# An encoder layer with mixture of experts: the final norm is moved into the last expert, and the last expert's rows are finished on chip

**Trace summary.** One profiled execution on the slowest core, in us unless ns is written; L12 is line 12 of the kernel. 1 busy time (PEld: TensorE's weight loads), 2 busy tenths in 40 slices (PEclk: granted clock), 3 DMA queues, 4 the chain that ended last, 5 costly groups with the idle time before them and its releaser, 6 DMA issues.

```text
span 2645.9 us, 46472 instructions
## 1 busy us (share of the span) xinstructions
PE 2466.8 (93%) x18269; PEld 1904.4 (72%) x18269; DVE 1653.1 (62%) x1448; ACT 1355.8 (51%) x1466; POOL 269.8 (10%) x191
## 2 busy tenths in 40 slices
PE   5999879519999999999999999999999999999994
PEld 4888768417777777777777777777777777777772
DVE  4334443577666766666666666676767666766663
ACT  5222322116555655565655556565556555655553
POOL 0010110010102020202020202020111102020000
PEclk8999889759999999999999999999999999999997
DMA  3110323607888888889897989798888888888875
GB/s 116 40 40 17 110 99 114 229 22 255 282 270 296 289 289 294 271 286 287 286 291 275 285 292 286 280 285 291 285 288 289 285 273 294 290 288 296 255 286 178
DMA packets 460730, 627.25 MB, mean 237 GB/s; under 512 B 21392, under 2 KB 400528, under 8 KB 460304
## 3 DMA queue, kind: packets, MB, share of 16 engines
q1 hardware_dynamic: 452176, 598.88, 67.1%
q0 software_dynamic: 8384, 25.71, 3.8%
HBM read 598.31 MB, written 26.21 MB: 236 GB/s over the span
## 4 chain that ended last, share of the span: by engine, by line
PE 91%; DVE 5%; DMA 1%; ACT 1%; issue 1%; SPq 0%; POOL 0%; POOLq 0%; ACTq 0%; DVEq 0%
PE ps L292 21%; PE ps L293 20%; PE ps L294 20%; PE ps L1191 12%; PE ps L1013 9%; PE ps L1203 6%; PE ps L1165 1%; DVE idx L902 1%; DVE A L904 1%; DVE vals L900 1%; PE ps L1124 1%; PE ps L1152 1%; DMA wo_raw<-in_w_out_dram 1%; DVE fo L991 0%; DVE wof_l L804 0%
## 5 line engine op out<-in xcount | busy, mean ns | idle before, releaser
L930 DVE TENSOR_TENSOR spl_l<-raw,spl_h 128x2048 fp32r<-128x2048 f32 x528 | 1210.1, 2292 | 651.3 <-ACT spl_h L630 645.7
L630 ACT ACTIVATE spl_h<-raw 128x2048 fp32r<-128x2048 f32 x528 | 1010.6, 1914 | 556.8 <-PE ps L294 556.8
L292 PE MATMUL ps<-spl_h,xT 128*128 128x512 f32 x1408 | 559.3, 397 | 5.6 <-DVE spl_l L930 5.6
L294 PE MATMUL ps<-spl_h,xT 128*128 128x512 f32 x1408 | 549.7, 390 | 0.0
L293 PE MATMUL ps<-spl_l,xT 128*128 128x512 f32 x1408 | 549.2, 390 | 0.0
L292 PEld LDWEIGHTS ps<-spl_h,xT 128*128 128x128 f32 x1408 | 264.5, 188 | 97.3 <-issue 38.7
L1191 PE MATMUL ps<-raw,xTs 128*32 128x256 f32 (+1 forms) x6144 | 324.1, 363 | 0.0
L294 PEld LDWEIGHTS ps<-spl_h,xT 128*128 128x128 f32 x1408 | 264.6, 188 | 55.9
L293 PEld LDWEIGHTS ps<-spl_l,xT 128*128 128x128 f32 x1408 | 264.8, 188 | 52.4
L292 PE MATMUL ps<-spl_h,g 128*128 128x512 f32 x704 | 281.8, 400 | 0.0
L293 PE MATMUL ps<-spl_l,g 128*128 128x512 f32 x704 | 275.3, 391 | 0.0
(11 more groups left out here) (188 smaller groups left out, 2157.1 us busy)
## 6 DMA issues: line engine op xcount, KB each, us to landing
raw<-in_w_up_dram SPq DMA_DIRECT2D x352, 512.0 KB, 6.1
raw<-in_w_gate_dram SPq DMA_DIRECT2D x352, 512.0 KB, 7.2
raw<-in_w_down_dram SPq DMA_DIRECT2D x176, 1024.0 KB, 8.6
win_raw<-in_w_in_dram SPq DMA_DIRECT2D x16, 512.0 KB, 3.9
xt<-in_x_dram SPq DMA_DIRECT2D x10, 512.0 KB, 8.6
xr<-in_x_dram SPq DMA_DIRECT2D x10, 512.0 KB, 4.0
acc_dram<-xr SPq DMA_DIRECT2D x10, 512.0 KB, 2.6
xn_dram<-xn SPq DMA_DIRECT2D x10, 512.0 KB, 2.9
```

Source lines behind the costliest of these rows:

```text
L292: eng.matmul(o, a_h, b_h, start=first, stop=False, skip_group_check=True)
L294: return eng.matmul(o, a_l, b_h, start=False, stop=last, skip_group_check=True)
L630: act.activation(spl_h[:, i % SPL, :], raw[:, i % RAW, :], ACT.Copy).then_inc(sh_ok, 1)
L930: dve.tensor_tensor(spl_l[:, i % SPL, :], raw[:, i % RAW, :], spl_h[:, i % SPL, :].bitcast(F32), ALU.subtract).then_inc(sl_ok, 1)
```

**Timings so far.**

| what | us |
|---|---|
| median time of three runs | 2646.32 |
| profiled execution, its own time | 2647.69 |
| its span | 2645.9 |
| TensorE busy, share of the span | 2466.8, 93% |
| VectorE, ScalarE busy | 1653.1, 1355.8 |
| ten reads of `acc` at the end, median from issue to landing | 8.4 |
| ten stores of `out`, median from issue to landing | 7.5 |

**Reference program.**

```python
def rmsnorm(x, g):
    var = jnp.mean(x * x, axis=-1, keepdims=True)
    return x * lax.rsqrt(var + EPS) * g

# 16 experts; cap = 128 rows of the large group, 32 of the small one
gates, idx = lax.top_k(aff.T, cap)
xe = jnp.take(xt, idx, axis=0)
a = jnp.einsum("ecd,edf->ecf", xe, w_gate)
b = jnp.einsum("ecd,edf->ecf", xe, w_up)
ye = jnp.einsum("ecf,efd->ecd", jax.nn.silu(a) * b, w_down) * gates[..., None]
x = x + jnp.zeros_like(xt).at[idx.reshape(-1)].add(ye.reshape(-1, d))
return rmsnorm(x, norm_final)
```

**Modification.** The reads of `acc` begin in the last expert once the small group's gate and up blocks are through and the scatters of experts 0 to 14 have landed. They go through four buffers: a tile is read, squared and rooted on ScalarE, scaled in place on VectorE, stored to `out`, and the buffer is read into again when the store has landed. `NORMS` says behind which unit of the last expert each tile's norm stands. The last expert's results are no longer added to `acc`: GpSimd gathers the 160 old rows from it (`accP`, `accS`), VectorE adds them to the gated results, they are normed, and an indirect DMA writes them over the stored rows of `out`. For the small group a matmul with a 0/1 table (`same`, built ahead of expert 0) sums the squares of a row's four parts. The gains of the norm are read in expert 0.

```diff
+FX = 4
+NORMS = {2 * NC + 2: (0,), 2 * NC + 3: (1,), 2 * NC + 4: (2,), 2 * NC + 5: (3,), 2 * NC + 6: (4,), 2 * NC + 7: (5,),
+         2 * NC + 8: (6, 7), 2 * NC + 9: (8, 9)}
 # SyncE
-            sp.wait_ge(pe_unit, E * UNITS)
-            sp.wait_ge(pe_s, E * BLOCKS)
-            sp.dma_start(gfin[:, :], norm_final.partition_broadcast(P)).then_inc(gfin_in, 16)
-            sp.wait_ge(added[0], 16 * E)
-            sp.wait_ge(added[1], 16 * E)
+            sp.wait_ge(pe_s, (E - 1) * BLOCKS + BATCHES)
+            sp.wait_ge(added[0], 16 * (E - 1))
+            sp.wait_ge(added[1], 16 * (E - 1))
+            for t in range(FX):
+                sp.dma_start(fx[t][:, :], acc_t[t]).then_inc(f_in[t], 16)
             for t in range(TILES):
-                sp.dma_start(fx[:, t, :], acc_t[t]).then_inc(f_in[t], 16)
-            for t in range(TILES):
+                s = t % FX
                 sp.wait_ge(fo_ok, t + 1)
-                sp.dma_start(out_t[t], fo[:, t, :]).then_inc(f_out, 16)
-            sp.wait_ge(f_out, 16 * TILES)
+                sp.dma_start(out_t[t], fx[s][:, :]).then_inc(f_out[s], 16)
+                if t + FX < TILES:
+                    sp.wait_ge(f_out[s], 16 * (t // FX + 1))
+                    sp.dma_start(fx[s][:, :], acc_t[t + FX]).then_inc(f_in[s], 16)
+            sp.wait_ge(z_out[0], 16)
+            sp.wait_ge(z_out[1], 16)
 # GpSimd
-            scatter(E - 1)
+            pool.wait_ge(added[0], (E - 1) * 16)
+            pool.wait_ge(added[1], (E - 1) * 16)
...
+            pool.indirect_dma_start(accP[:, :], None, acc,
+                                    bass.IndirectOffsetOnAxis(sidx[:, 0:1], 0)).then_inc(acc_in[0], 16)
+            pool.indirect_dma_start(accS[:, :], None, acc_q,
+                                    bass.IndirectOffsetOnAxis(sidx[:, 1:2], 0)).then_inc(acc_in[1], 16)
+            for s in range(FX):
+                pool.wait_ge(f_out[s], 16 * len(range(s, TILES, FX)))
+            pool.wait_ge(z_ok[0], 1)
+            pool.indirect_dma_start(out, bass.IndirectOffsetOnAxis(sidx[:, 0:1], 0), yP[:, :], None).then_inc(z_out[0], 16)
+            pool.wait_ge(z_ok[1], 1)
+            pool.indirect_dma_start(out_q, bass.IndirectOffsetOnAxis(sidx[:, 1:2], 0), yS[:, :], None).then_inc(z_out[1], 16)
 # ScalarE: in expert(), behind unit i of the last expert, and behind its end
+            def row_norm(t):
+                act.wait_ge(f_in[t % FX], 16 * (t // FX + 1))
+                act.activation(fsq[:, :], fx[t % FX][:, :], ACT.Square, accum_out=fss[:, t:t + 1]).then_inc(fs_ok, 1)
+                act.wait_ge(fs_ok, t + 1)
+                act.activation(fss[:, TILES + t:TILES + t + 1], fss[:, t:t + 1], ACT.Sqrt, bias=eps[:, 0:1],
+                               scale=1.0 / D).then_inc(frt_ok, 1)
+                    if last:
+                        for t in NORMS.get(i, ()):
+                            row_norm(t)
...
+            act.wait_ge(z_sum[0], 1)
+            act.activation(fsq[:, :], yP[:, :], ACT.Square, accum_out=zss[:, 0:1]).then_inc(z_sq[0], 1)
+            act.wait_ge(z_sq[0], 1)
+            act.activation(zrt[:, 0:1], zss[:, 0:1], ACT.Sqrt, bias=eps[:, 0:1], scale=1.0 / D).then_inc(z_rt[0], 1)
+            act.wait_ge(z_sum[1], 1)
+            act.activation(fsq[:, 0:DQ], yS[:, :], ACT.Square, accum_out=zss[:, 1:2]).then_inc(z_sq[1], 1)
+            act.wait_ge(z_ps, 1)
+            act.activation(zrt[:, 1:2], bank(7)[:, 0:1], ACT.Sqrt, bias=eps[:, 0:1], scale=1.0 / D).then_inc(z_rt[1], 1)
 # VectorE: row_scale(t) stands behind unit i of the last expert as row_norm(t) does on ScalarE
+            def row_scale(t):
+                dve.wait_ge(frt_ok, t + 1)
+                dve.reciprocal(frr[:, t:t + 1], fss[:, TILES + t:TILES + t + 1]).then_inc(fr_ok, 1)
+                dve.wait_ge(fr_ok, t + 1)
+                dve.scalar_tensor_tensor(out=fx[t % FX][:, :], in0=fx[t % FX][:, :], scalar=frr[:, t:t + 1], in1=gfin[:, :],
+                                         op0=ALU.mult, op1=ALU.mult).then_inc(fo_ok, 1)
+            for k, (z, ps_, acc_rows) in enumerate(((yP, bank(4, 2), accP), (yS, bank(6)[:, 0:DQ], accS))):
+                if k == 0:
+                    dve.wait_ge(pe_unit, E * UNITS)
+                    dve.wait_ge(cg_ok, E * 4)
+                else:
+                    dve.wait_ge(pe_s, E * BLOCKS)
+                dve.wait_ge(acc_in[k], 16)
+                dve.scalar_tensor_tensor(out=z[:, :], in0=ps_, scalar=cgate[:, k:k + 1], in1=acc_rows[:, :],
+                                         op0=ALU.mult, op1=ALU.add).then_inc(z_sum[k], 1)
+            for k, (z, gain) in enumerate(((yP, gfin), (yS, gfinq))):
+                dve.wait_ge(z_rt[k], 1)
+                dve.reciprocal(zrr[:, k:k + 1], zrt[:, k:k + 1]).then_inc(z_rr[k], 1)
+                dve.wait_ge(z_rr[k], 1)
+                dve.scalar_tensor_tensor(out=z[:, :], in0=z[:, :], scalar=zrr[:, k:k + 1], in1=gain[:, :],
+                                         op0=ALU.mult, op1=ALU.mult).then_inc(z_ok[k], 1)
 # TensorE
+            pe.wait_ge(same_ok, 2 * QS - 2)
+            pe.wait_ge(z_sq[1], 1)
+            pe.matmul(bank(7)[:, 0:1], same[:, :], zss[:, 1:2], start=True, stop=True).then_inc(z_ps, 1)
```

More of the change, by code:

```diff
@@ L66, in build @@
     out_t = out.rearrange("(t p) d -> t p d", p=P)
+    out_q = out.rearrange("t (q d) -> (t q) d", q=QS)
     win_v = w_in[0].rearrange("(k p) e -> p k e", p=P)
@@ L153, in build @@
         pvs = at("pvs", 114 * KB + 512, [P, P])
[L155 to L158, removed]
+        fx = [at(f"fx{n}", o * KB, [P, D]) for n, o in enumerate((76, 80, 86, 90))]
+        accP = at("accP", 99 * KB, [P, D])
+        accS = at("accS", 103 * KB, [P, DQ])
+        gfin = at("gfin", 104 * KB, [P, D])
+        gfinq = at("gfinq", 108 * KB, [P, DQ])
+        same = at("same", 109 * KB, [P, P])
+        fsq = at("fsq", 110 * KB, [P, D])
         M0 = 116 * KB + 256
@@ L182, in build @@
         frr = at("frr", M0 + 320, [P, TILES])
+        zss = at("zss", M0 + 448, [P, 2])
+        zrt = at("zrt", M0 + 480, [P, 2])
+        zrr = at("zrr", M0 + 512, [P, 2])
         qidxT = at("qidxT", M0 + 384, [P, E], U32)
@@ L281, in build @@
         lone = sem("lone")
-        f_in = [sem(f"f_in{t}") for t in range(TILES)]
+        f_in = [sem(f"f_in{s}") for s in range(FX)]
+        f_out = [sem(f"f_out{s}") for s in range(FX)]
+        acc_in = [sem(f"acc_in{s}") for s in range(2)]
+        same_ok = sem("same_ok")
+        z_sum = [sem(f"z_sum{s}") for s in range(2)]
+        z_sq = [sem(f"z_sq{s}") for s in range(2)]
+        z_ps = sem("z_ps")
+        z_rt = [sem(f"z_rt{s}") for s in range(2)]
+        z_rr = [sem(f"z_rr{s}") for s in range(2)]
+        z_ok = [sem(f"z_ok{s}") for s in range(2)]
+        z_out = [sem(f"z_out{s}") for s in range(2)]
         gfin_in = sem("gfin_in")
@@ L287, in build @@
         fo_ok = sem("fo_ok")
-        f_out = sem("f_out")
         def three(eng, o, a_h, a_l, b_h, b_l, first, last):
@@ L369, in block_of @@
                 return min(n for n in range(BLOCKS) if ENDS[n] >= i)
-            for i in range(UNITS):
-                if i >= RAW:
-                    sp.wait_ge(pe_s, block_of(i - RAW) + 1)
+            for i in range(RAW):
+                load_unit(0, i)
+            sp.wait_ge(routed, 1)
+            sp.dma_start(gfin[:, :], norm_final.partition_broadcast(P)).then_inc(gfin_in, 16)
+            for q in range(QS):
+                sp.dma_start(gfinq[q * CAPS:(q + 1) * CAPS, :],
+                             norm_final[q * DQ:(q + 1) * DQ].partition_broadcast(CAPS)).then_inc(gfin_in, 16)
+            for i in range(RAW, UNITS):
+                sp.wait_ge(pe_s, block_of(i - RAW) + 1)
                 load_unit(0, i)
@@ L381, in _ @@
                     load_unit(e, i)
-            sp.wait_ge(sl_ok, E * UNITS)
-            sp.wait_ge(gl_ok, E * NC)
-            sp.wait_ge(pe_unit, E * UNITS)
-            sp.wait_ge(pe_s, E * BLOCKS)
-            sp.dma_start(gfin[:, :], norm_final.partition_broadcast(P)).then_inc(gfin_in, 16)
-            sp.wait_ge(added[0], 16 * E)
-            sp.wait_ge(added[1], 16 * E)
+            sp.wait_ge(pe_s, (E - 1) * BLOCKS + BATCHES)
[3 more added lines that the diff above has]
+                sp.dma_start(fx[t][:, :], acc_t[t]).then_inc(f_in[t], 16)
             for t in range(TILES):
-                sp.dma_start(fx[:, t, :], acc_t[t]).then_inc(f_in[t], 16)
-            for t in range(TILES):
+                s = t % FX
                 sp.wait_ge(fo_ok, t + 1)
-                sp.dma_start(out_t[t], fo[:, t, :]).then_inc(f_out, 16)
-            sp.wait_ge(f_out, 16 * TILES)
+                sp.dma_start(out_t[t], fx[s][:, :]).then_inc(f_out[s], 16)
[4 more added lines that the diff above has]
+            sp.wait_ge(z_out[1], 16)
         @block.gpsimd
@@ L485, in _ @@
                 scatter(e)
-            scatter(E - 1)
+            pool.wait_ge(added[0], (E - 1) * 16)
```

(25 more changed lines are left out.)

**Forecast.** Bound: the tail, 41.2 us after the matmuls. Tile 9 arrives 2607.2, is scaled 2610.4; 160 rows done 2615.0, scatter landed 2624.4, closing about 3 us: span 2627.4. Forecast 2626 us, range 2617 to 2634.

**After the run.** The edit hardly moved the run time (-0.37%).

The changed kernel takes 2637.34 us (median of 6 runs, 2636.18 to 2638.63) against 2646.89 us for the kernel before in the same comparison: a ratio of 0.9963, 95% interval 0.9951 to 0.9976. It is 9.5 us faster, and outside the predicted range on the slow side.

What follows compares the result with a forecast made beforehand.

Steps and rivals of the forecast that it cites:

- the chain of stores and reloads: Four buffers serving ten tiles under the last down projection: store 2.6 us, load 3.21 us, tile 9 arriving near 2607.2.
- the first norm: Start of the tile norms moved under the last down projection, put at about 2580.7.
- counter-case: Stores and reloads take queued medians, 7.5 and 8.4 us; tile 9 comes at 2634, kernel takes 2654 us; slower: chance 0.03.
- strongest way to the other side: Six serial store hops at queued medians, 7.5 and 8.4 us, bring tile 9 at 2634: 2654 us; slower: chance 0.03.
- the unqueued one: Store-and-reload case with DMA otherwise idle: store 2.6 us, load 3.21 us, tile 9 near 2607.2, span 2627.4.
- norms among the splits: ScalarE, last down projection: norms of about 1.6 us fit idle stretches up to 3.80 us; no TensorE stall worth a microsecond.
- the last tile's norm and scaling: After tile 9 arrives near 2607.2, its norm and scale, ahead of the 160 rows, end near 2610.4.
- sum, roots and scaling of the 160 rows: After tile 9's scale: sum 1.3, square and root 1.6, scaling 1.5 us, ending at 2615.0.
- the scatter: Write of the last expert's finished rows: 9.4 us to landing, at 2624.4; a plain write maybe a little sooner.
- closing: End of the span after the scatter lands at 2624.4: about 3 us, giving 2627.4.

**Why the prediction missed: the way was right, the time of the store-and-reload chain was not.**

**Main cause.** The final norm of seven of the ten tiles did leave the tail, but the tail then waited for the last three, which turned over through four buffers. In the changed kernel the time from TensorE's last main pass to the end of the span fell from 41.3 to 29.0 us; 15.5 us of what is left is VectorE waiting for and finishing the last tiles before it touches the last expert's rows. With a buffer of its own for every tile, and the same bytes read and stored, the kernel took 2622.34 us in place of 2637.34: the reuse of buffers costs 15.0 us. With three buffers in place of four it took 2643.14 us, 5.8 us more.

**The step that failed.** The prediction followed the chain of stores and reloads with 2.6 us for a store and 3.2 us for a load, durations measured with little else under way, and so had the last tile on chip at 2607.2, almost when TensorE is through. It landed at 2619.5, 12.3 us later. The parts:

- The chain began 3.9 us later than reckoned, if the 2580.7 that the prediction gives for the first norm is read as the first store, as its own counter-case needs it (six stores of 7.5 us and a reload of 8.4 us from there end at its 2634). The first store left at 2584.6. The whole last down projection stood 2.3 us later in this trace, and the first tile, queued behind the last weights, was 11.3 us in coming and held the first norm up for another 1.8 us.
- Six hops, from the first store to the last reload, took 30.8 us. The prediction's times leave 23.3 us for them; its six stores of 2.6 us are 15.6 of these, and the rest it does not itemise. A store waited for by SyncE took 4.3 to 5.5 us in five cases of six, each 0.4 to 1.3 us behind a reload; only the first, alone, took 2.6 us. With the reloads issued by GpSimd on its own queue the kernel took 2630.35 us, 7.0 us less. A store that left 1.0 us behind a reload was slow there too, at 6.5 us, but SyncE no longer waited for one store before it issued the next. So the serial order on SyncE is shown to be a cost, 7.0 of the 15.0 us of reuse.
- A reload took 4.0 to 4.1 us, not 3.2.

The danger was named in the prediction, as its strongest way to the other side (each transfer at its queued median of 7.5 or 8.4 us: 2654 us). The chain ran at about 5 us a hop, which lies between the two cases; the range held only the unqueued one with a small margin.

The Trainium skill, in "DMA: Bandwidth & Descriptors", "Anatomy of one DMA", gives a fit for one transfer that GpSimd issues, 2.0 us and the bytes at 436 GB/s. That makes an estimate of 3.2 us for one tile; the last reload on GpSimd's queue took 5.4 us, and the measurement decides.

**What else the prediction said.**

- That norms among the splits would not hold TensorE up: this held. The last expert's down projection ended 2.3 us later than before, and it had begun 2.3 us later too (ScalarE's first split in it 2570.57 against 2568.27), so it took as long, and TensorE was busy in all of its last 17 us.
- That the last tile's norm and scaling take 3.2 us from its landing: it was 2.9 us, from 2619.5 to 2622.4.
- That sum, roots and scaling of the 160 rows take 4.6 us (the three parts given for it add up to 4.4): 4.3 us were measured, from 2622.4 to 2626.7.
- That the scatter takes 9.4 us from the finished rows, a plain write perhaps a little less: it was 4.8 us. This term was mis-sized by 4.6 us in the kernel's favour and hid part of the miss, by luck: the prediction had allowed the plain write only a little.
- That about 3 us of closing follow: 4.4 us.

Together: 12.3 us for the tiles, less 0.3, 0.3 and 4.6, plus 1.4, is 8.5 us, the difference between the predicted span of 2627.4 and the measured 2635.9. The forecast of 2626 us took that span almost for the time, which is 1.8 us above it in both traces (2647.69 against 2645.9, 2637.69 against 2635.9): by its own sum it would have been 2629.2 us.

**Left open.** Why the last down projection stood 2.3 us later. VectorE's table for the row sums, built ahead of expert 0, accounts for about 0.2 us (the first split behind it trails ScalarE's by 2.14 us in place of 1.95), and 1.8 us were there already at the end of the routing, ahead of any instruction that the change adds; in the three experiments TensorE's last main pass ended 1.1 to 1.4 us later than before, not 2.3. Part of it is spread between executions: the first split of expert 0, up to which the changed kernel and the three experiments run the same program, starts between 583.6 and 584.7 in their traces, and at 582.7 before the change. No experiment was made on it.

**What to carry to other kernels.**

When work is moved under a stage through a few rotating buffers, cost the rotation as a serial chain of its own: store, wait, reload, and the next store, with the times that transfers have when they run beside each other, and ask whether the chain ends before the stage does. In this case it ended 12.6 us after TensorE, and buffers that the stage itself had just finished with were free to take its place. An engine that waits for a store before it issues the next command also holds up the stores of tiles that are ready; with the reloads on a second engine's queue, 7.0 of the 15.0 us came back.

**What the runs showed of the hardware.**

- The indirect write of 128 rows of 4 KB landed 3.4 us after its issue, and that of the small group's 32 rows 2.6 us. As many rows with an add at the destination took 8.7 and 7.6 us in the kernel before (medians of the last two experts, one of them beside streaming weights; the last expert's alone, with no weights under way but the read of the norm's gains, took 7.9 and 6.7 us). The two writes also go to different tensors, and no run changes the add alone. These are the lines of the view of transfers, first before, then after:

```profile
acc_dram<-yP,sidx POOLq DMA_INDIRECT x2, 8.7
acc_dram<-yS,sidx POOLq DMA_INDIRECT x2, 7.6
```

```profile
out_dram<-yP,sidx POOLq DMA_INDIRECT x1, 3.4
out_dram<-yS,sidx POOLq DMA_INDIRECT x1, 2.6
```

- A store of 512 KB took 2.6 us to land alone and 4.3 to 5.5 us when it left 0.4 to 1.3 us behind a read of 512 KB on the same queue. With the reads on GpSimd's queue the median store took 3.9 us and the median read 5.5 us, and a store that left 1.0 us behind a read took 6.5 us.
